# One store of V per tile, from rows gathered by head and block

### What is the reference?

```python
u = layer_norm(x) * (1.0 + scale[:, None]) + shift[:, None]
proj = jnp.einsum('bsd,de->bse', u, w_in)
q, k, v, z_a, bg, cg, xin, z_c = jnp.split(proj, IN_SPLITS, axis=-1)
...
# diff_attention, per block of queries:
s = jnp.einsum('bhiqd,bhikd->bhiqk', q_blk, k).astype(jnp.float32)
s = s + bias[None, :, None]
s = jnp.where((rel <= 0)[None, None, None], s, NEG_INF)
p = jax.nn.softmax(s, axis=-1)
a = p[:, :, 0] - lam * p[:, :, 1]
return jnp.einsum('bhqk,bhkd->bhqd', a.astype(v.dtype), v)
...
out = jnp.einsum('bsd,de->bse', merged, w_out)
return layer_norm(DEEPNORM_ALPHA * x + (1.0 + gate[:, None]) * out, ln_gain, ln_bias)
```

### What does the change do?

The buffer's axes are reordered from block, head to head, block, so that the four blocks of one head lie one behind the other on a partition, as they do in `v_scr`. Each eviction writes its four heads 520 elements apart, where they were 130 apart. The four stores of a tile, one after each block, become one after the last block; its pieces are 4 x 130 values, 1040 bytes. Loads of V in the attention depend on one store per tile in place of four.

```diff
-            vsb = [sba(f"vsb{i}", [128, 4, 8, 130], BF16) for i in range(2)]
+            vsb = [sba(f"vsb{i}", [128, 8, 4, 130], BF16) for i in range(2)]
...
-                       reads=[("v_scr", t, a) for t in range(4 * pc, 4 * pc + 4) for a in range(4)],
+                       reads=[("v_scr", t) for t in range(4 * pc, 4 * pc + 4)],
...
-                        evac(vsb[s][:, a, cn * 4:(cn + 1) * 4, 0:128], pv(b).rearrange("p (h d) -> p h d", h=4),
+                        evac(vsb[s][:, cn * 4:(cn + 1) * 4, a, 0:128], pv(b).rearrange("p (h d) -> p h d", h=4),
                              reads=[], writes=bk(*b) + [("vsb", s, a, cn)])
                         if hook:
                             hook(2 * a + cn)
-                    sc.dma("sp", v_scr[:, :, t * 4 + a, :].rearrange("h p d -> p h d"), vsb[s][:, a, :, :],
-                           reads=[("vsb", s, a, cn) for cn in range(2)] + [("vsb1", s)], writes=[("v_scr", t, a)])
+                sc.dma("sp", v_scr[:, :, t * 4:t * 4 + 4, :].rearrange("h p a d -> p h (a d)"),
+                       vsb[s][:].rearrange("p h a d -> p h (a d)"),
+                       reads=[("vsb", s, a, cn) for a in range(4) for cn in range(2)] + [("vsb1", s)], writes=[("v_scr", t)])
```

### Where does the old version spend its time?

How to read it: one execution, slowest core, us unless ns; L and a number is a source line. 1 busy time by engine, 2 the same in 40 slices (tenths; PEclk the granted TensorE clock), 3 DMA queues, 4 the chain that set the end, 5 groups by cost and what they waited for, 6 DMA issues and landing times.

```text
span 3837.0 us, 90501 instructions; the slowest of 8 cores (3820.7 to 3837.0 us)
## 1 busy us (share of the span) xinstructions
PE 3737.2 (97%) x34254; PEld 2089.4 (54%) x34254; DVE 1418.6 (37%) x3505; ACT 2342.2 (61%) x2753; POOL 481.7 (13%) x451
## 2 busy tenths in 40 slices
PE   7999999999999999999999999999999999999998
PEld 3344444566666666666666666666544444444443
DVE  4354454222232332323322223233555544333334
ACT  1122222799999999999999999999111122222221
POOL 0000000000000000000000000000222213333334
PEclk8799999999999999999999999999999999999999
DMA  8999999420102102002020020000122235222222
GB/s 246 162 156 166 140 157 113 88 72 16 61 17 66 34 18 71 18 17 73 18 72 17 17 72 6 28 6 7 57 77 66 67 104 187 83 77 78 99 76 78
DMA packets 228868, 286.24 MB, mean 75 GB/s; under 512 B 109363, under 2 KB 187699, under 8 KB 222300
## 3 DMA queue, kind: packets, MB, share of 16 engines
q1 hardware_dynamic: 222684, 263.31, 31.3%
q10 hardware_dynamic: 5760, 17.14, 1.2%
HBM read 196.25 MB, written 84.16 MB: 73 GB/s over the span
## 4 chain that ended last, share of the span: by engine, by line
PE 88%; DVE 3%; DMA 3%; issue 2%; POOL 1%; ACT 1%; SPq 0%; DVEq 0%; ACTq 0%; POOLq 0%
PE ps L225 87%; ACT PB L236 1%; DMA wv<-w_ada 1%; POOL wX L239 1%; PE ps L228 1%; DMA wX<-w_gate 1%; DMA wX<-x_own 1%; DMA stgA<-w_in 1%; DVE wX L247 1%; SPq L111 0%; DVE PB L239 0%; DVE TX L243 0%; POOL MQ L239 0%; POOL rs L239 0%; DVE XO L247 0%
## 5 line engine op out<-in xcount | busy, mean ns | idle before, releaser
L236 ACT ACTIVATE PB<-ps 128x1024 bf16<-128x1024 f32 (+1 forms) x2176 | 1959.5, 1074 | 35.6 <-PE ps L225 19.1
L225 PE MATMUL ps<-VT,PB 128*128 128x129 bf16 x16896 | 1351.3, 221 | 21.6 <-DVE PB L239 20.9
L225 PEld LDWEIGHTS ps<-VT,PB 128*128 128x128 bf16 x16896 | 971.7, 97 | 467.6 <-issue 454.4
L225 PE MATMUL ps<-QT,KT 64*128 64x256 bf16 x8704 | 843.6, 268 | 18.4 <-ACT PB L236 3.2
L225 PE MATMUL ps<-uTc,wX 128*128 128x512 bf16 x2560 | 559.1, 379 | 1.8 <-ACT ga L236 1.8
L239 DVE TENSOR_TENSOR PB<-PB,TPb 128x768 bf16<-128x768 bf16 (+2 forms) x376 | 144.3, 406 | 1013.0 <-ACT PB L236 1012.7
L225 PEld LDWEIGHTS ps<-QT,KT 64*128 64x128 bf16 x8704 | 293.5, 93 | 262.8 <-issue 56.0
L225 PEld LDWEIGHTS ps<-uTc,wX 128*128 128x128 bf16 x2560 | 250.1, 98 | 302.2 <-issue 2.3
L239 POOL TENSOR_TENSOR MQ<-MQ,mhalf 128x2 f32<-128x2 f32 x128 | 91.0, 711 | 1947.3 <-DVE MQ L247 1947.3
L225 PE MATMUL ps<-uT,wk 128*128 128x512 bf16 x1024 | 239.2, 393 | 12.3 <-DVE uT L244 9.5
L225 PE MATMUL ps<-wv,uT 128*128 128x512 bf16 x1024 | 232.5, 390 | 0.0
(11 more groups left out here) (126 smaller groups left out, 2697.8 us busy)
## 6 DMA issues: line engine op xcount, KB each, us to landing
xt<-x_kv SPq DMA_DIRECT2D x16, 2048.0 KB, 16.1
stgW<-w_in SPq DMA_DIRECT2D x20, 1024.0 KB, 6.2
v_scr<-vsb SPq DMA_DIRECT2D x64, 260.0 KB, 17.9
VT<-v_scr SPq DMA_DIRECT2D x32, 520.0 KB, 10.8
kT_scr<-ksb SPq DMA_DIRECT2D x16, 1024.0 KB, 16.0
KT<-kT_scr SPq DMA_DIRECT2D x32, 512.0 KB, 10.7
uTc<-uT_scr SPq DMA_DIRECT2D x16, 1024.0 KB, 8.7
wX<-x_own ACTq DMA_DIRECT2D x32, 512.0 KB, 9.5
```

The costliest lines, as they stand in the source:

```text
L225: return lambda e: e.matmul(out, lhsT, rhs, start=start, stop=stop)
L236: return lambda e: e.activation(out, in_, func, **kw)
```

### What were the times without the change?

| what | value |
|---|---|
| median of 3 runs | 3844.39 us (3842.01 to 3846.04) |
| the profiled execution | 3838.51 us |
| its span on the slowest core, core 2 | 3837.0 us |
| TensorE busy | 3737.2 us, 97% |
| ScalarE busy | 2342.2 us, 61% |
| VectorE busy | 1418.6 us, 37% |
| stores of V (`v_scr<-vsb`) | 64 of 260.0 KB, 17.9 us median from issue to landing |
| loads of w_in into `stgA`, 0 to 800 us | 12 of 1024.0 KB, 11.5 us median to landing |
| packets on the DMA engines | 228868, of them 109363 under 512 B |

### What was predicted before the run?

TensorE was taken as the limit of the first 700 us, except early tiles, where it waits 3.7 + 3.6 = 7.3 us for evictions. Taking 7 us gave 3844 - 7 = 3837 us, 3828 to 3846 in 8 of 10 cases.

### Faster or slower?

Change in run time: -0.17%.

The changed kernel took 3839.11 us in the median of 18 runs, the kernel before 3843.98 us in 18 runs beside it; the ratio is 0.9983, with a 95% interval of 0.9975 to 0.9992. That is 6.5 us of 3844 (3 to 10 us by the interval). Runs that a disturbance of a die made some per cent longer count in these medians, but not in the ratio or in anything that follows. The profiled execution took 3843.04 us, the longest of those that count, and that of the kernel before, 3838.51 us, was shorter than each of the 18 runs (3839.48 us and up). So the two profiles show which waits changed, but they do not add up to the 6.5 us.

What follows compares the result with a forecast made beforehand.

Steps and rivals of the forecast that it cites:

- a stall of TensorE: Early tiles, 120 to 160 us: TensorE waits 3.7 + 3.6 = 7.3 us for V evictions; the change should remove most.
- The mechanism: Early tiles: loads of w_in are issued without a store ahead, at least 7.16 us sooner, and share engines with fewer packets.
- packets by themselves buy no time: First 700 us, where TensorE is the limit: shorter packets by themselves gain nothing, however full the DMA engines look.
- The steady tiles: From 400 to 500 us TensorE is busy 99.80 of 100 us, so V stores landing sooner are worth nothing.
- The sum: Early tiles: waits of 3.7 us for ScalarE's and 3.6 us for VectorE's eviction, 7.3 us, taken as 7 us.
- a little more: Early tiles: the granted clock, 0.77 and 0.69 there, may add a small gain; no size given.
- taken as untouched: The attention after the first stage: claimed to stay as it is, with no change in time.
- The rival: The single 1,040 KB store holds up loads of x and w_in, a second 7 us stall: 3851 us; slower 0.08.

### Why was the prediction right, and which of its reasons were not?

The forecast was 3837 us, 7 us less than before, for a stall of TensorE that the change would take out of the first tiles. The measured ratio is 0.9983, 6.5 us, and the time 3839.11 us. The main cause is what was forecast: TensorE's wait for the evictions of V and K between 100 and 200 us, 7.6 us in the mean of the cores before, is 0 on all eight after. With long stores in tiles 0 and 1 alone it is 0.1 us; with long stores everywhere else and short ones there it is 8.1 us and the time does not move (0.9999). (The time of the former, 1.0004, did not show the gain; its attention was 4.9 us longer, of which more below.)

**The mechanism was half wrong: the pieces do it, not the place.** The prediction gave the gain first to the loads of w_in being issued without a store ahead of them, and named the fewer packets beside it; elsewhere, it said, packets by themselves buy no time (it called them shorter, while the pieces became longer and fewer). The load was indeed issued sooner: on core 2 the second piece of w_in was issued by 119.70 us, where it had been 129.39. But with the four short stores moved behind the tile and nothing else changed, TensorE's wait for evictions of V fell from 5.7 to 0.3 us in the mean of the cores and that for evictions of K rose from 1.9 to 7.3 us, behind a late load of x: 7.6 us of stall again. With long pieces and a store left in the middle of the tile, ahead of both loads, the stall was 0.5 us. With the order of semaphore waits fixed the times say the same: the late place alone 0.9991 (0.9965 to 1.0018), the long pieces alone 0.9926 (0.9911 to 0.9942).

What the packets cost can be estimated. On core 2 from 0 to 700 us the sync engine's queue had 118613 packets and 102.7% of 16 engines before, 70508 and 62.9% after, for 113.44 and 116.32 MB: (1.027 - 0.629) x 16 x 700 us / 48105 packets, about 93 ns of an engine's time for each packet saved, about 64 on core 3 and 128 on core 1. (A share above 100% says that the times of packets overlap, so waiting is in it.) A single issue of the short store took 0.36 to 12.21 us on core 2, one of the long store 0.36 to 0.48 us; so the store of 1024 pieces is not slow to issue by itself, and the long issues come, it seems, from what the queue already holds. As long as it is full of short pieces, whichever load comes next is late.

The Trainium skill, page "DMA: Bandwidth & Descriptors", section "Specifications", puts the size from which a transfer runs at line rate at 512 B; pieces of 260 B lie below it and pieces of 1040 B above, and the traces agree in direction: a store of 260 KB landed 17.9 us after its issue before, one of 1040 KB 10.4 us after it now. The Trainium skill, the same page, section "Queues, rings and completion order", says that an engine takes the descriptors of a queue in ring order; the load of x behind four short stores, waited for 18.0 us in one piece, agrees.

**The steady tiles were judged rightly.** From 400 to 500 us TensorE was busy 99.11 to 99.80 of 100 us on the eight cores before and 99.16 to 99.84 after, though the DMA share fell from 1.01 to 0.55 in their mean.

**The size was right for the cores that set the time, with some luck.** The sum took the 7.3 us of one core in one profile; the eight cores had 2.9 to 20.9 us. Two things that it left out bear on the size.

The first is the clock, which was to give "a little more". At full speed 20 us were to hold 102 matmuls, but with the change core 2 had 76 from 120 to 140 us at a granted 0.81, busy for 19.82 us. Where a core ran at a granted 0.81 in the early tiles, the stall was mostly 3 to 7 us, and in the two profiles the attention of the six cores that had 0.79 to 0.82 in both began 0.9 to 9.3 us earlier, 4.3 us in the mean. Where a core ran at 1.00 until the stall, its matmuls reached the late loads sooner: the stall of such cores was 9 to 23 us in the kernels with short pieces, and their attention began at 679 to 701 us, against 662 to 670 us with little or no stall. Over the runs of a pair of kernels, before and after, with the same order of waits in both, the change was worth 7.7 us on the cores with the low clock and 25.8 us on those with the high one. As the slowest of eight cores sets the time, one core at 0.81 hides the larger gain. In the runs behind the ratio every core of the changed kernel had the low clock (0.986 to 0.989 in the mean of an execution), so 7 us was near what such cores gain. The larger gain showed on one chip where all eight cores stood at 1.00, with the long pieces alone (0.9926).

The second is the attention, which was taken as untouched. Its code is, but each build issues an instruction's semaphore waits in an order of its own, and this alone moves the kernel by 0.29% (TensorE's wait last 0.9988, first 1.0017). The changed kernel's build had 25.7 us of ScalarE waits in the attention against 19.3 us, and an attention 1.9 us longer. With the same fixed order in both, the change is worth 0.9959 / 0.9988 = 0.9971, about 11 us on that chip, where 0.17% was measured between the two builds as they were. But the intervals of the two ratios, 0.9936 to 0.9982 and 0.9978 to 0.9997, just overlap, so 0.9971 does not differ from 0.9983 beyond them: that the drawn order took part of the gain is likely, and not shown.

**The rival did not happen.** A lump of 1,040 KB was to hold up the loads behind it. It was issued in 0.48 us, and VectorE's wait for the piece of w_in fell from 25.5 to 5.6 us on core 2; that piece now lies ahead of the store, and TensorE had no stall behind the load of x, which lies behind it.

What stays open: which order the two measured builds drew, so that the share of it in the 0.17% is not known better than from one profile each; why what follows the attention was 2.7 us longer in the profile of the changed kernel; whether the count of stores matters beside that of their pieces, as the kernels with long pieces also have fewer stores; why some cores are granted 1.00 in the early tiles and others 0.81; and by which steps a wait for TensorE that stands first costs ScalarE more, which was shown in its effect only.

### What carries over to other kernels?

Price a store by its pieces, not by its bytes alone: here a queue full of short pieces delayed whatever load came next, and moving the store only chose another victim. Look for the gain where some engine already waits behind that queue; a lower DMA share in a stage where TensorE was full was worth nothing here. Before half a per cent is explained, fix everything that a build may draw anew, such as the order of waits taken from a set: here it was as large as the change.

### What did the runs show of the hardware?

There was a steady granted clock between the two levels: neither 1.2 nor 2.4 GHz but 0.81 of the latter, held while TensorE was busy all the time. With the change, core 2 has it from 100 to 180 us, and 1.00, the 2.4 GHz level, from 200 to 240 us; its chain has 49 matmuls in 13.04 us at 0.81 (266 ns each) and 49 of the same line in 10.74 us (219 ns) after 200 us, at 1.00. In the kernel before, core 5, idle but for 0.11 us from 130 to 140 us, shows the lower level, 1.2 GHz (us; busy us (x instructions) of PE, PEld, DVE, ACT, POOL; granted clock, DMA share, GB/s).

```profile
120.00:130.00 10.00, 4.16 (x20) 1.67 (x17) 0.00 (x0) 0.00 (x0) 0.00 (x0) 0.94 0.81 91
130.00:140.00 10.00, 0.11 (x1) 0.14 (x2) 0.00 (x0) 2.65 (x3) 0.00 (x0) 0.50 1.00 115
140.00:150.00 10.00, 8.18 (x24) 2.83 (x22) 0.00 (x0) 2.40 (x5) 0.00 (x0) 0.71 0.71 89
```

The Trainium skill, page "TensorE: Matmul & The Clock Gate", Part 1, names a peak-current limiter that takes a whole die to 13/16 of the full clock. The level agrees with the 0.81 here. The die does not: with long stores in the first two tiles alone, cores 2 and 3 were at 1.00 and cores 0 and 1 of the same die at 0.82 in the same stretch, 100 to 200 us. In every profile where both levels occur, the two cores of a pair (0 and 1, 2 and 3, and so on) had the same one. Nor did every execution have the 0.81: with long pieces and the fixed order of waits all eight cores stood at 1.00 from 100 to 200 us, and the spans and mean clocks of three of them over the whole execution were

```profile
core 0: 3802.9 us, clock 0.995
...
core 4: 3797.0 us, clock 0.995
...
core 7: 3808.3 us, clock 0.994
```

against 0.987 to 0.989 and 3825.2 to 3841.5 us for the eight cores in the profile of the changed kernel.
